# Where the norms of the last stage stand in the order, and which engines compute them

## What was changed

The order of the last stage is changed, and three parts of its norms are cut up. The norm pieces are labels of their own (`nm`), with the first operation on VectorE and the second on ScalarE. The sums of group a come one output chunk of b earlier, and its pieces stand between the output chunks of b. The sums of group b come after the first gate chunk of a, and its pieces stand between the gate and up chunks 1 to 3 of a; b's own first gate chunk follows four gate/up pairs of a instead of three pairs. The final products (`fx`) of the first half stand one by one behind the labels of the second half's merging. At the end, all the sums of group 2 and seven of the eight of group 3 are issued inside the last down chunk, after 10 of its 22 matmuls.

```diff
+    def mark(kind, g, first, n):
+        for c in range(first, first + n):
+            t.order.append((kind, g, c))
...
+        finals = [(g, c) for g in (a - 2, a - 1) for c in range(8)] if h else []
...
-                late(("wao", g, c))
-                late(("gb", g, c))
-                late(("wco", g, c))
+                for kind in ("wao", "gb", "wco"):
+                    late((kind, g, c))
+                    if finals:
+                        mark("fx", *finals.pop(0), 1)
...
+        done = 0
         for c in range(8):
-            if c == 2:
+            if c == 1:
                 late(("st1", a))
             late(("wo", b, c))
-        for f in range(NFF):
-            if f == 3:
+            for n in (0, 0, 1, 1, 1, 1, 2, 2)[c:c + 1]:
+                mark("nm", a, done, n)
+                done += n
+        for f in range(4):
+            late(("g", a, f), [("g", h, f), ("u", h, f)])
+            if f == 0:
                 late(("st1", b))
-                for i in range(3):
-                    late(("g", b, i))
-                    late(("u", b, i))
+            else:
+                n, k = ((0, 0), (0, 1), (2, 2), (5, 1))[f]
+                mark("nm", b, n, k)
+            late(("u", a, f))
+            n, k = ((0, 0), (1, 1), (4, 1), (6, 2))[f]
+            mark("nm", b, n, k)
+        for f in range(4):
+            late(("g", b, f))
+            late(("u", b, f))
+        for f in range(4, NFF):
             late(("g", a, f), [("g", h, f), ("u", h, f)])
             late(("u", a, f))
-            if f >= 3:
-                late(("g", b, f))
-                late(("u", b, f))
+            late(("g", b, f))
+            late(("u", b, f))
         for c in range(8):
             late(("d", a, c), [("d", h, c, i) for i in range(3)])
+            if h and c == 7:
+                late(("st2", a))
+                mark("fx", a, 0, 2)
             late(("d", b, c))
...
-    late(("st2", 2))
-    late(("st2", 3))
+    mark("fx", NG - 2, 2, 6)
+    late(("st2", NG - 1))
+    mark("fx", NG - 1, 0, 8)
...
+            def sums(label, lo, hi):
+
+                kind, g = label
+                b, full = begin(label) if lo == 0 else (T.bank[label][0], s["fl%d" % T.bank[label][0]])
+                src = "wo" if kind == "st1" else "d"
+                held = actT if kind == "st1" else m2T
+                for c in range(lo, hi):
+                    need(SQ[(src, g, c)])
+                    m = e.matmul(bank(b), ones[:, :], held[:, c, hcol(g)], start=(c == 0), stop=(c == 7))
+                if hi == 8:
+                    m.then_inc(full, 1)
...
+                    if kind == "st1" or g < NG - 2:
+                        sums(label, 0, 8)
+                    elif g == NG - 1:
+                        sums(label, 7, 8)
...
+                        if label == ("d", NG - 1, 7) and k == 10:
+                            sums(("st2", NG - 2), 0, 8)
+                            sums(("st2", NG - 1), 0, 7)
...
+                elif kind == "nm":
+                    c = label[2]
+                    n = 32 + 8 * g + c
+                    e.wait_ge(s["xh"], n + 17)
+                    e.activation(out=m2T[:, c, hcol(g)], in_=xh[(n + 16) % NXH], func=AF.Identity, scale=gsT[:, 8 + c:9 + c],
+                                 bias=modT[:, 24 + c:25 + c]).then_inc(s["hw"], 1)
...
-                elif kind == "st1":
-                    need(NORM[label][0])
-                    normed(lambda c: x1[:, c, hcol(g)], rs[g % 2], lambda c: m2T[:, c, hcol(g)], 8, 24, 0, 8, 32 + 8 * g)
-                elif kind == "st2":
-                    need(NORM[label][0])
-                    for c in range(8):
-                        e.scalar_tensor_tensor(out=x1[:, c, hcol(g)], in0=x1[:, c, hcol(g)], scalar=vecs[:, V_GFIN + c:V_GFIN + c + 1],
-                                               in1=rs[g % 2], op0=ALU.mult, op1=ALU.mult).then_inc(s["fx"], 1)
+                elif kind == "nm":
+                    c = label[2]
+                    n = 32 + 8 * g + c
+                    if c == 0:
+                        need(NORM[("st1", g)][0])
+                    e.wait_ge(s["hw"], n - NXH + 1)
+                    e.tensor_tensor(out=xh[(n + 16) % NXH], in0=x1[:, c, hcol(g)], in1=rs[g % 2], op=ALU.mult).then_inc(s["xh"], 1)
+                elif kind == "fx":
+                    c = label[2]
+                    if c == 0:
+                        need(NORM[("st2", g)][0])
+                    e.scalar_tensor_tensor(out=x1[:, c, hcol(g)], in0=x1[:, c, hcol(g)], scalar=vecs[:, V_GFIN + c:V_GFIN + c + 1],
+                                           in1=rs[g % 2], op0=ALU.mult, op1=ALU.mult).then_inc(s["fx"], 1)
```

More of the change, by code:

```diff
@@ L735, in _ @@
                 elif kind in ("st1", "st2"):
-                    b, full = begin(label)
-                    src = "wo" if kind == "st1" else "d"
-                    held = actT if kind == "st1" else m2T
-                    for c in range(8):
-                        need(SQ[(src, g, c)])
-                        m = e.matmul(bank(b), ones[:, :], held[:, c, hcol(g)], start=(c == 0), stop=(c == 7))
-                    m.then_inc(full, 1)
+                    if kind == "st1" or g < NG - 2:
+                        sums(label, 0, 8)
+                    elif g == NG - 1:
+                        sums(label, 7, 8)
                 elif kind in ("g", "u"):
```

## The program it belongs to

```python
merged = jax.nn.sigmoid(g_a) * y_a + jax.nn.sigmoid(g_b) * y_b
x = x + gate_m * (merged @ w_out[l])
h2 = rms_norm(x, g_norm_ffn[l]) * (1.0 + scale_f) + shift_f
ff = (jax.nn.silu(h2 @ w_ffn_gate[l]) * (h2 @ w_ffn_up[l])) @ w_ffn_down[l]
x = x + gate_f * ff
...
out = rms_norm(x, g_final)
```

## Where the time went without the edit

| what | value |
|---|---|
| median of 3 runs | 1264.15 us (1263.23 to 1265.32) |
| profiled execution, its own time | 1265.05 us |
| its span, slowest core | 1263.5 us |
| TensorE busy | 1119.2 us, 89% |
| VectorE busy | 617.8 us, 49% |
| ScalarE busy | 496.8 us, 39% |
| chain that ended last | PE 78%, DVE 8%, ACT 5%, issue 4%, DMA 4% |
| mean granted TensorE clock, core 2 | 0.973 |

### Profiler output for the unedited kernel

How to read it: one execution, slowest core, us unless ns; L and a number is a source line. 1 busy time by engine, 2 the same in 40 slices (tenths; PEclk the granted TensorE clock), 3 DMA queues, 4 the chain that set the end, 5 groups by cost and what they waited for, 6 DMA issues and landing times.

```text
span 1263.5 us, 17290 instructions; the slowest of 8 cores (1253.9 to 1263.5 us)
## 1 busy us (share of the span) xinstructions
PE 1119.2 (89%) x5207; PEld 481.2 (38%) x5308; DVE 617.8 (49%) x798; ACT 496.8 (39%) x641; POOL 136.1 (11%) x256
## 2 busy tenths in 40 slices
PE   1367769889999999999979999999999979999994
PEld 0123324333333333344424444444444424444441
DVE  6246649578885555534463334211644654433114
ACT  2244322498999999622331111111322421111111
POOL 4000000000100000111101111111111111111100
PEclk9999989999999999999989999999999989999997
DMA  9974120013627222575436555556995436555514
GB/s 177 191 142 100 33 48 2 10 17 44 92 35 169 31 30 35 74 108 78 60 44 88 79 76 71 70 78 88 197 199 75 67 51 80 73 82 67 77 24 134
DMA packets 70213, 100.98 MB, mean 80 GB/s; under 512 B 23920, under 2 KB 28528, under 8 KB 70128
## 3 DMA queue, kind: packets, MB, share of 16 engines
q0 software_dynamic: 37824, 67.94, 38.8%
q1 hardware_dynamic: 32304, 31.93, 10.1%
HBM read 153.21 MB, written 8.39 MB: 128 GB/s over the span
## 4 chain that ended last, share of the span: by engine, by line
PE 78%; DVE 8%; ACT 5%; issue 4%; DMA 4%; SPq 1%; DVEq 0%; another core or an unknown queue 0%; POOL 0%; ACTq 0%; POOLq 0%
PE psb L749 24%; PE psb L556 18%; PE psb L758 12%; PE psb L671 9%; PE psb L689 7%; DMA KV<-w_ada_c 4%; DVE xha L903 3%; PE psb L650 3%; DVE U L1107 2%; ACT U L846 1%; PE psb L718 1%; PE psb L592 1%; PE psb L741 1%; PE psb L598 1%; ACT xha L846 1%
## 5 line engine op out<-in xcount | busy, mean ns | idle before, releaser
L846 ACT ACTIVATE U<-psb 128x1024 bf16<-128x1024 f32 x171 | 169.5, 1021 | 8.1 <-PE psb L671 7.4
L671 PE MATMUL psb<-U,KV 128*128 128x512 bf16 x498 | 149.3, 379 | 11.7 <-ACT U L846 5.1
L749 PE MATMUL psb<-U,KV 128*128 128x512 bf16 x658 | 150.7, 385 | 9.2 <-DVE U L905 8.4
L1078 DVE RECIPROCAL tt<-psb 64x512 f32<-64x512 f32 x32 | 107.3, 3355 | 74.9 <-PE psb L689 74.7
L788 ACT ACTIVATE tt<-psb 128x512 f32<-128x512 f32 x93 | 55.4, 597 | 211.4 <-PE psb L749 118.6
L749 PE MATMUL psb<-U,wr 128*128 128x512 bf16 x503 | 115.7, 385 | 9.6 <-DVE U L905 9.1
L1099 DVE SCALAR_TENSOR_TENSOR U<-psb,small,U 128x512 f32<-128x512 f32 x64 | 47.1, 749 | 145.9 <-PE psb L758 127.9
L689 PE MATMUL psb<-U,KV 128*128 128x512 bf16 x336 | 100.7, 380 | 0.8 <-ACT U L846 0.3
L749 PEld LDWEIGHTS psb<-U,KV 128*128 128x128 bf16 x672 | 66.1, 98 | 91.9 <-issue 14.6
L846 ACT ACTIVATE xha<-psb 128x1024 bf16<-128x1024 f32 x85 | 86.7, 1020 | 6.3 <-PE psb L671 5.1
L749 PEld LDWEIGHTS psb<-U,wr 128*128 128x128 bf16 x512 | 50.3, 98 | 73.5 <-issue 15.3
(11 more groups left out here) (162 smaller groups left out, 1378.4 us busy)
## 6 DMA issues: line engine op xcount, KB each, us to landing
KV<-w_gu_c POOLq DMA_DIRECT2D x42, 256.0 KB, 5.0
U<-x_t SPq DMA_DIRECT2D x32, 256.0 KB, 17.8
wr<-w_ada_c POOLq DMA_DIRECT2D x32, 256.0 KB, 7.3
U<-x_t SPq DMA_DIRECT2D x16, 512.0 KB, 13.8
wr<-w_gu_c POOLq DMA_DIRECT2D x32, 256.0 KB, 4.9
out<-U SPq DMA_DIRECT2D x32, 256.0 KB, 5.1
KV<-w_ada_c POOLq DMA_DIRECT2D x4, 1024.0 KB, 29.8
U<-U SPq DMA_DIRECT2D x128, 32.0 KB, 1.9
```

What stands on the lines that cost most here:

```text
L671: m = e.matmul(bank(2 * (N % 2) + i), kT[:, hd, kt * 128:(kt + 1) * 128], qT[:, hd, :], start=True, stop=True)
L749: m = e.matmul(bank(b), w[:, k, :], m2T[:, k, hcol(g)], start=(k == 0), stop=(k == 7))
L846: e.activation(out=pT[N % NPT], in_=PSB[N % 2][:, :], func=AF.Exp, scale=ATTN_SCALE).then_inc(s["exp"], 1)
L1078: e.reciprocal(out=rec[o, :], in_=b[dn, lo:lo + 512]).then_inc(s["rc"], 1)
```

## A guess before measuring

TensorE was taken to set the last stage's time, other engines mattering where it waits. Gains 11 - 3.6 + 4 + 1.5 made 13 us, so 1251.5 us, range 1241 to 1257.5.

## On the chip

Faster: a run takes 0.95% less time than it did.

The kernel takes 1252.3 us (median of 18 runs) against 1264.78 us for the kernel before (18 runs): a ratio of 0.9905, 95% interval 0.9894 to 0.9917, so 12.0 us less (10.5 to 13.4).

What follows compares the result with a forecast made beforehand.

Steps and rivals of the forecast that it cites:

- four places in which TensorE waits: Last stage: second norm of each half 11 us gained, first norm -3.6, final products 4, tail 1.5.
- Norm of b: Second norm of each half: two-engine chain slower than TensorE, last piece about 5 us late; 7 of 12.6 us stay, 11 gained.
- Norm of a: First norm of each half: last two pieces behind the last output chunk, about 1.8 us more waiting a half, -3.6.
- likeliest case: Whole kernel at 1251.5 us, first norms costing 3.6 us of waiting; faster by over 0.2% given 0.94.
- Final products between the merging's labels: At the merging: the 2.29 us wait and the half-speed matmuls behind it go, 4 us gained.
- Tail: Kernel end: with 15 of 16 sums inside the last chunk, two final products come before it ends, gaining 1.5 us.
- One size inside the chain: Norm pieces crossing from VectorE (0.68 us) to ScalarE: the ScalarE part taken at about 0.6 us.
- The way to slower: Crossing waits and tanh queue exceed old serial norm, 7 us each half, clock low at first norm too; near 1268; slower 0.03.

## Review

### Why the prediction was right, and which of its sizes were off

The forecast was 1251.5 us, and 1252.3 us were measured; it rested on four places in which TensorE waits, which could be added up (11 - 3.6 + 4 + 1.5 = 12.9 us, which is 1251.3 us from the median of 1264.15; 1251.5 is a rounding). That they add up holds: the second norms alone gave 7.3 us, the spread final products alone 4.3 and the changed tail alone 2.3, together 13.9, and the whole change 12.0 (10.5 to 13.4), which agree within their intervals. The timelines say the same: from before to after, the median over the eight cores falls by 7.3 us at the norms, 4.1 at the merging and 1.9 in the tail.

The table has what TensorE loses at the norms in the first and the second half: the time beyond 0.216 us for each matmul, from the start of a's first gate chunk until full pace is back. What falls ahead of b's sums (before) or ahead of b's first gate chunk (after) is put down to the norm of a. It is worked out from the starts of TensorE's weight loads.

| kernel, core | loss at norm of a, us | loss at norm of b, us |
|---|---|---|
| before, core 2 | 0.6, 0.7 | 13.1, 12.6 |
| changed, core 2, the slowest | 3.9, 4.0 | 6.0, 7.6 |
| changed, the five cores without low clock at a | 2.3, 2.4 | 7.6, 7.4 |
| changed, both operations of a piece on VectorE, core 0 | 5.2, 5.3 | 7.9, 7.8 |
| changed, one more pair of chunks ahead of b's, core 2 | 2.3, 4.0 | 1.6, 1.5 |

**Main cause.** The largest part of the measured 12.0 us is the norm of group b in each half. Its sums and pieces now stand behind a gate chunk and ahead of seven other chunks of group a, so TensorE works while they are made. Its loss there, waits and half-speed matmuls, fell from 25.6 us, both halves together, to 13.6 on core 2. The norm of group a takes 6.5 us of these 12.0 back, so the norms net 5.5 us on this core; over the eight cores the median is 7.3, which is also what the norms alone gave on the chip (4.9 to 9.7). The split of the pieces over two engines is needed for this net gain: with both operations kept on VectorE in the new order, the kernel was only 6.8 us under the old one instead of 12.0. The loss at b was still about 10 us less than before, but that at a 9 us more.

**Norm of b: right in mechanism and nearly in size.** The prediction said that tanh, gate product, norm pieces, up product and next tanh form a chain slower than TensorE, that the last piece comes about 5 us late and the low clock adds 1.7, and that 7 of 12.6 us stay, 11 gained. On core 2 the pieces came 4.5 us late in each half, the rest, nearly all of it low clock, was 1.6 us in the first and 3.1 in the second, and 12.0 were gained; on the five other cores 10.6. One more pair of chunks put ahead of b's first gate chunk, with the same work, made the kernel 11.9 us quicker than the changed one; 10.4 us of that stand at the norms of b. That shows that these pieces being late, and not a bank or a weight, set the loss.

**Norm of a: the term that was too small on the slowest core.** The prediction counted 1.8 us more waiting in each half for the last pieces, 3.6 in all. The waiting grew by 1.6 us in each half on every core. What the prediction left out of its likeliest case is the clock: on three of the eight cores, after waits of 0.33, 0.85 and 0.33 us within 4.1 us, the granted clock fell to 0.50 (1.2 GHz), and the eight sums behind took 3.49 us instead of 1.89. That is about 1.7 us more in each half, 6.5 in all instead of 3.6. On the other five cores the same waits were followed by sums at full pace, and the norm of a cost 3.3 us in both halves together. With the pieces dealt out earlier, none behind the last output chunk, waits and slow matmuls both vanished and the kernel was 7.4 us quicker than the changed one. So the prediction fits the usual core closely (7.3 us at the norms against the forecast 11 - 3.6 = 7.4), and the slowest core less: there the norms came out at 5.5 us. That the span of this core fell by 13.4 us all the same is luck, for its last transfers ended 2.5 us sooner behind the last product than before.

**Final products between the merging's labels: right.** 4 us forecast; 4.1 on the timeline, 4.3 alone on the chip.

**Tail: right in mechanism, slightly small.** 1.5 us forecast for two products ahead of the last residual; VectorE's last product comes 1.9 us earlier, and alone the part gave 2.3 (1.1 to 3.5). Behind the last product, the span of core 2 ends another 2.5 us sooner, but the median over the eight cores shows 0.4 us there.

**One size inside the chain.** A piece on ScalarE was taken at 0.6 us, the time of a tanh; it takes 0.81 us alone and about 0.75 in a row. The Trainium skill, page "ScalarE: Activation LUTs", section "What ACT_TABLE_LOAD costs", says that each per-partition pointer operand adds about 93 ns; the piece has two (scale and bias) and the square has none, and the trace agrees: 0.808 us on average against 0.629. The change turned 0.41 us of VectorE's work per piece into twice that on ScalarE, and was still worth it.

**The way to slower**, a slow two-engine chain with the clock low at both norms, came true in its second part alone and on three cores: the clock did fall at a's norm there, but the chain was not slower than forecast.

Open is how much of the norms' gain the place of the sums and how much the longer lead of other chunks brings by itself; no run separates them. Open is also why the clock falls on some cores and not on others after the same waits.

### What to carry to other kernels

When a serial step is hidden behind other work, compare the pace of its whole chain, over every engine that it crosses in order, with the pace of the work that hides it; what the chain is late by is the loss, and one more piece of hiding work can be worth as much as the move itself (about 10 us here). Count a set of short waits of TensorE as a possible drop of its clock, not only as their sum. And put the last pieces of a step ahead of the last chunks of the work that hides it, not behind them.

### What the runs showed of the hardware that was not expected

- Waits of 0.33, 0.85 and 0.33 us within 4.1 us, none of them long, were followed by a granted clock of 0.50, but not each time: in the changed kernel on three of eight cores, in both halves. In the kernel with one more pair of chunks ahead of b's first gate chunk the same three waits stand in both halves; the clock fell on two of eight cores in the first half and on seven in the second. On core 2 the sums behind the waits took 1.89 us and 3.17:

```profile
639.23 1.89 PE L723 MATMUL psb<-KV,ones 128*128 128x512 bf16 x8
...
988.57 3.17 PE L723 MATMUL psb<-KV,ones 128*128 128x512 bf16 x8
```

- A ScalarE operation of 128x512 with a per-partition scale and bias took 0.81 us, bf16 to bf16, where the square without them (f32 to bf16) took 0.63 and VectorE's same step 0.41.
- The time from the last product to the end of the span, in which the last of sixteen output transfers of 256 KB land, varied between the cores of one execution from 3.2 to 6.0 us before and from 2.9 to 5.1 after; a difference of one core's drain is no evidence about a change.
